# A two-block transformer step: first norm in pieces, small vectors issued earlier, output turned in more banks

### What is the reference?

```python
def _rmsnorm(x, g):                       # first block, eps 1e-6
    y = x * lax.rsqrt(jnp.mean(x * x, axis=-1, keepdims=True) + RMS_EPS)
    return y * g

# first block, layer 0
hn = _rmsnorm(x, norm1[0])
proj = hn @ nsa_w_in                      # 1024 -> 768 + 6*256 + 36 + 256
...                                       # mixers, memory attention, FFNs
# second block, its end
h = h + sqrelu_mlp(rmsnorm(h, norm_ff_g), w_ff1, w_ff2)
return rmsnorm(h, final_g)
```

### Which lines change?

Small vectors of the SP queue are issued behind the second panel, which is the input's second half, and no longer behind the first weight panel. `high` and `low` of the first norm, the input's copies and the first weight split are interleaved on ScalarE and VectorE; the gain columns are scaled right after their copy; the squares start between the splits, and PE takes the row sums after the fourth product tile (`NBANK - 1`) and not after the second. Four weight panels are split ahead of the first root, and not three. At the end, the last square is added by VectorE and not by GpSimd; the second half row's turns go to banks 4, 6, 7 and the first output bank, three of them ahead of the row sums; VectorE takes out all first half rows and ScalarE all second ones.

```diff
--- before.py
+++ after.py
@@ -852,7 +852,9 @@
         n2f = deferred(xT, (yT,), ("final_g_2", 0), [acc_a], eps_col=1, colr=rcol[:, 0:TT])
         out_sb = blk(0, 4, D)
 
-        out_tiles = [(tile("va"[i % 2]), i % TT, i // TT) for i in range(2 * TT)]
+        out_tiles = [(tile("va"[i // TT]), i % TT, i // TT) for i in range(2 * TT)]
+        for (t, _, _), b in zip(out_tiles[TT:], (4, 6, 7, out_tiles[0][0].bank)):
+            t.bank = b
 
 
         nread = 0
@@ -914,7 +916,7 @@
                     sp.wait_ge(*panels[p["n"] - NSLOT]["until"])
                 for dst, src in p["parts"]:
                     sp.dma_start(dst, src).then_inc(landed[p["slot"]], 16)
-                if p["n"] == 2:
+                if p["n"] == 1:
                     sp.wait_ge(rows_clear, 1)
                     for dst, src in vec_dmas[1::2]:
                         sp.dma_start(dst, src).then_inc(vec_in, 16)
@@ -956,10 +958,10 @@
                         link(ms(qscale[gg * HD:gg * HD + HD, gp * 3 + r:gp * 3 + r + 1], HD ** -0.5 / slopes[h]))
             pool.nop().then_inc(consts, 1)
 
-            def sums(dn):
+            def sums(dn, kn=None):
 
                 u = dn["a0"]
-                for k in range(1, dn["k"]):
+                for k in range(1, kn or dn["k"]):
                     for i, acc in enumerate(dn["accs"]):
                         pool.wait_ge(d_sq, dn["q0"] + k * len(dn["accs"]) + i + 1)
                         if u:
@@ -1082,7 +1084,7 @@
             sums(n2b)
             attention("xa")
             sums(n2c)
-            sums(n2f)
+            sums(n2f, KC - 1)
 
 
         @block.tensor
@@ -1239,7 +1241,7 @@
                                       (vb[:, POS:POS + 2 * CS], rows[0:2 * CS, 2, :])])
                 turned(t, [(bank[t.bank][:, tt * P:tt * P + P], x_panels[tt // 2]["v"][:, tt % 2, k * P:k * P + P]) for tt in range(TT)])
             pe.wait_ge(consts, 1)
-            gemm(nsa_q, n1a, n1a, 1)
+            gemm(nsa_q, n1a, n1a, NBANK - 1)
             gemm(cmp_jobs)
             arrived(mem_panel)
             for k, t in enumerate(mem_tiles):
@@ -1645,11 +1647,20 @@
             gemm(wxo_jobs)
             gemm(ff1_jobs, n2c, n2c)
             split_sum(ff2_halves, 2 * FT)
-            for n, (t, tt, kh) in enumerate(out_tiles):
+            def turned_out(t, tt, kh):
                 pe.wait_ge(d_hi, n2f["c"] + 4 * kh + 4)
-                if n == TT:
-                    row_sums(n2f)
-                turned(t, [(bank[t.bank][:, k * P:k * P + P], yT[:, kh * 4 + k, tt * P:tt * P + P]) for k in range(4)])
+                for k in range(4):
+                    last = nc.tensor.transpose(bank[t.bank][:, k * P:k * P + P], yT[:, kh * 4 + k, tt * P:tt * P + P], ident[:])
+                last.then_inc(acc_full, 1)
+
+            for t, tt, kh in out_tiles[0:TT]:
+                opened(t)
+                turned_out(t, tt, kh)
+            for t, tt, kh in out_tiles[TT:-1]:
+                turned_out(t, tt, kh)
+            row_sums(n2f)
+            read_out(pe, [out_tiles[0][0]])
+            turned_out(*out_tiles[-1])
 
 
         @block.scalar
@@ -1682,7 +1693,7 @@
             def high(dn, k):
 
                 if k == 0 and dn is n1a:
-                    act.wait_ge(cols_ready, 1)
+                    read_out(act, [vec_tile])
                 A(dn["dst"][0][:, k, 0:dn["n"]], dn["src"][:, k, 0:dn["n"]], ACT.Identity, scale=dgain(dn, k)).then_inc(d_hi, 1)
 
             def square(dn, k):
@@ -1804,16 +1815,33 @@
             for dst, src in vec_dmas[0::2]:
                 act.dma_start(dst, src).then_inc(vec_in, 16)
             exp_ln()
-            for k, t in enumerate(x_tiles):
-                if t.eng == "a":
-                    copy_out(t, xT[:, k, :], bank[t.bank][:])
+
+            def taken(k):
+                copy_out(x_tiles[k], xT[:, k, :], bank[x_tiles[k].bank][:])
+
+            def scaled(k):
+                read_out(act, [x_tiles[k]])
+                high(n1a, k)
+
+            taken(1)
+            taken(3)
+            scaled(0)
+            scaled(1)
+            taken(5)
             split_to(0)
-            for k, t in enumerate(x_tiles):
-                read_out(act, [t])
-                high(n1a, k)
+            scaled(2)
+            scaled(3)
+            taken(7)
+            for k in range(4, KC):
+                scaled(k)
+            split_to(1)
+            for k in range(4):
+                square(n1a, k)
             split_to(splits_until(AHEAD, 0))
-            for k in range(KC):
+            for k in range(4, KC):
                 square(n1a, k)
+            act.wait_ge(cols_ready, 1)
+            split_to(NBANK - 1)
             root(n1a).then_inc(d_root, 1)
             plain(nsa_q)
             for t, _, _, _, _ in cmp_jobs:
@@ -2336,17 +2364,24 @@
                         output(groups[i - TO_VALUES])
 
 
-            for k, t in enumerate(x_tiles[0:KC // 2]):
-                if t.eng == "v":
-                    copy_out(t, xT[:, k, :], bank[t.bank][:])
+            def taken(k):
+                copy_out(x_tiles[k], xT[:, k, :], bank[x_tiles[k].bank][:])
+
+            taken(0)
+            taken(2)
             tile_in(vec_tile)
             link(V.tensor_copy(cols[:, 0:POS + 2 * CS], bank[vec_tile.bank][:, 0:POS + 2 * CS]))
+            link(V.tensor_scalar(cols[:, 0:vec["final_norm"]], cols[:, 0:vec["final_norm"]], HS, None, ALU.mult))
             dve.nop().then_inc(evac_v, 1)
-            for k, t in enumerate(x_tiles):
-                if k >= KC // 2 and t.eng == "v":
-                    copy_out(t, xT[:, k, :], bank[t.bank][:])
+            taken(4)
+            low(n1a, 0)
+            low(n1a, 1)
+            taken(6)
+            split_to(0)
+            for k in range(2, KC):
+                low(n1a, k)
+            split_to(splits_until(AHEAD, 0))
             nf, nx, nb = (vec[n] for n in ("final_norm", "norm_mix_g_2", "sb_norm_g_2"))
-            V.tensor_scalar(cols[:, 0:nf], cols[:, 0:nf], HS, None, ALU.mult)
             V.tensor_scalar(cols[:, nx:nx + 4 * KC], cols[:, nx:nx + 4 * KC], HS, None, ALU.mult)
             link(V.tensor_scalar(cols[:, nb:nb + 4], cols[:, nb:nb + 4], HS, None, ALU.mult))
             V.tensor_tensor(cols[:, nx:nx + KC], cols[:, nx:nx + KC], cols[:, nf:nf + KC], ALU.mult)
@@ -2356,10 +2391,7 @@
             V.tensor_scalar(omu[:, 0:20], cols[:, vec["rw_mu"]:vec["rw_mu"] + 20], -1.0, 1.0, ALU.mult, ALU.add)
             V.tensor_scalar(omu[:, 20:21], MUC(20), -1.0, 1.0, ALU.mult, ALU.add).then_inc(cols_ready, 1)
             dve.wait_ge(cols_ready, 1)
-            split_to(0)
-            for k in range(KC):
-                low(n1a, k)
-            split_to(splits_until(AHEAD, 0))
+            split_to(NBANK - 1)
             def placed(n):
 
                 t, _, dst, v, c = cmp_jobs[n]
@@ -2916,6 +2948,10 @@
             hidden(2 * FT + FFT - 1)
             add_half(ff2_halves[0], None, FF_SCALE ** -2)
             add_half(ff2_halves[1], None, FF_SCALE ** -2)
+            u = n2f["a0"] + KC - 2
+            dve.wait_ge(d_sq, n2f["q0"] + KC)
+            dve.wait_ge(d_sum, u)
+            V.tensor_tensor(acc_a, acc_a, ntmp[:, u % 2, :], ALU.add).then_inc(d_sum, 1)
             dve.wait_ge(d_root, n2f["r"] + 1)
             for t, tt, kh in out_tiles:
                 if t.eng == "v":
```

### Where does the old version spend its time?

How to read it: one execution, slowest core, us unless ns; L and a number is a source line. 1 busy time by engine, 2 the same in 40 slices (tenths; PEclk the granted TensorE clock), 3 DMA queues, 4 the chain that set the end, 5 groups by cost and what they waited for, 6 DMA issues and landing times.

```text
span 2268.7 us, 36213 instructions
## 1 busy us (share of the span) xinstructions
PE 2104.8 (93%) x15475; PEld 1145.5 (50%) x15617; DVE 1138.3 (50%) x1754; ACT 826.7 (36%) x1344; POOL 275.5 (12%) x343
## 2 busy tenths in 40 slices
PE   6988889999999998799999999998998888999998
PEld 3656554444444344688744444554565435444444
DVE  3865763545432368665545445234537454655221
ACT  4334773323322663332243234323335335222122
POOL 2221331000000010222210000102012113000000
PEclk8998999999999999999999999998999999999999
DMA  5442002343222212000033332241320021323220
GB/s 132 125 140 75 2 1 57 112 111 93 97 98 86 90 56 75 21 22 4 3 87 99 110 95 102 93 139 57 112 75 20 19 75 38 112 93 111 94 92 37
DMA packets 203844, 173.61 MB, mean 77 GB/s; under 512 B 20416, under 2 KB 179332, under 8 KB 203684
## 3 DMA queue, kind: packets, MB, share of 16 engines
q1 hardware_dynamic: 202778, 170.34, 24.6%
q10 hardware_dynamic: 906, 0.96, 0.2%
HBM read 169.18 MB, written 2.10 MB: 75 GB/s over the span
## 4 chain that ended last, share of the span: by engine, by line
PE 79%; DVE 9%; ACT 6%; issue 3%; POOL 1%; SPq 1%; DMA 0%; POOLq 0%; ACTq 0%; DVEq 0%
PE banks L1117 45%; PE banks L1160 17%; PE banks L1408 4%; PE banks L1198 2%; ACT w_hi L1668 2%; POOL arena L967 1%; DVE w_lo L2199 1%; PE banks L1218 1%; PE banks L1420 1%; PE banks L1175 1%; PE banks L1597 1%; ACT arena L1773 1%; PE banks L1520 1%; ACT arena L2041 1%; DVE banks L2297 1%
## 5 line engine op out<-in xcount | busy, mean ns | idle before, releaser
L1117 PE MATMUL banks<-arena,w_hi 128*128 128x512 f16 (+3 forms) x2099 | 615.2, 374 | 5.5 <-DVE arena L2219 3.3
L2199 DVE TENSOR_TENSOR w_lo<-wring,w_hi 128x2048 bf16<-128x2048 f32 (+3 forms) x162 | 356.0, 2199 | 472.7 <-ACT w_hi L1668 468.9
L1668 ACT ACTIVATE w_hi<-wring 128x2048 f16<-128x2048 f32 (+3 forms) x162 | 294.8, 1822 | 461.6 <-PE banks L1160 266.2
L1117 PE MATMUL banks<-arena,w_lo 128*128 128x512 f16 (+1 forms) x1080 | 404.2, 374 | 3.4 <-issue 0.2
L1160 PE MATMUL banks<-arena,w_hi 128*128 128x512 f16 (+1 forms) x1178 | 354.9, 381 | 10.8 <-DVE xT L2276 4.4
L1117 PEld LDWEIGHTS banks<-arena,w_hi 128*128 128x128 f16 x2160 | 211.2, 98 | 251.8 <-DVE arena L2219 5.7
L967 POOL TENSOR_TENSOR arena<-arena,ntmp 128x512 f32<-128x512 f32 (+1 forms) x80 | 102.2, 1278 | 1268.6 <-ACT ntmp L1698 1263.1
L1117 PE MATMUL banks<-h_hi,w_hi 128*128 128x512 f16 (+1 forms) x624 | 240.0, 385 | 12.8 <-DVE h_lo L2219 8.6
L1117 PE MATMUL banks<-h_hi,w_lo 128*128 128x512 f16 (+1 forms) x624 | 239.1, 383 | 2.3 <-issue 0.2
L1160 PE MATMUL banks<-arena,w_lo 128*128 128x512 f16 x608 | 231.1, 380 | 2.0
L1117 PE MATMUL banks<-h_lo,w_hi 128*128 128x512 bf16 (+1 forms) x583 | 223.6, 384 | 0.0
(11 more groups left out here) (389 smaller groups left out, 2691.5 us busy)
## 6 DMA issues: line engine op xcount, KB each, us to landing
wring<-in_w_ffn_in SPq DMA_DIRECT2D x88, 512.0 KB, 5.0
wring<-in_w_ff SPq DMA_DIRECT2D x32, 1024.0 KB, 5.2
wring<-in_w_ffn_out SPq DMA_DIRECT2D x20, 1024.0 KB, 5.0
wring<-in_rw_w_in SPq DMA_DIRECT2D x11, 1024.0 KB, 5.2
wring<-in_w_in SPq DMA_DIRECT2D x11, 1024.0 KB, 5.2
wring<-in_nsa_w_in SPq DMA_DIRECT2D x7, 1024.0 KB, 5.3
wring<-in_w_mem_kv SPq DMA_DIRECT2D x4, 1024.0 KB, 5.1
wring<-in_w_o SPq DMA_DIRECT2D x4, 1024.0 KB, 5.1
```

Source lines behind the costliest of these rows:

```text
L1117: last = mm(v, p[0], p[1], start=(i == 0), stop=(i == len(prods) - 1))
L1668: A(w_hi[:, at[0] % NSPLIT, 0:w["size"]], wring[:, w["slot"], 0:w["size"]], ACT.Copy).then_inc(split_hi, 1)
L2199: V.tensor_tensor(w_lo[:, sl, 0:w["size"]], wring[:, w["slot"], 0:w["size"]], w_hi[:, sl, 0:w["size"]], ALU.subtract).then_inc(split_lo, 1)
```

### What were the times without the change?

| what | before |
|---|---|
| median of 3 runs | 2275.28 us (2270.05 to 2275.33) |
| profiled execution, its own time | 2270.67 us |
| span of its profile | 2268.7 us |
| PE busy in the span | 2104.8 us (93%) |
| DVE, ACT, POOL busy | 50%, 36%, 12% |
| PE busy from 9 to 24 us, 24 to 40 us | 7.88 of 15.00, 11.88 of 16.00 |
| PE busy from 40 to 60 us, 60 to 80 us | 19.66 of 20.00, 19.95 of 20.00 |
| DVE busy from 60 to 80 us, 80 to 100 us | 15.47 of 20.00, 19.24 of 20.00 |
| PE busy from 2256 us to the end | 4.44 of 12.70 |

### What happened to the run time?

About level: a run takes 0.35% less time than it did.

| what | before | after |
|---|---|---|
| median of 6 runs each | 2273.24 us (2270.05 to 2278.71) | 2263.57 us (2262.77 to 2265.22) |
| ratio after to before | | 0.9965 (95%: 0.9955 to 0.9975) |
| profiled execution, its own time | 2270.67 us | 2262.99 us |
| span of its profile | 2268.7 us | 2261.1 us |
| PE, DVE, ACT, POOL busy | 93%, 50%, 36%, 12% | 93%, 51%, 37%, 12% |

The kernel is faster: by 8.0 us as the ratio has it (5.7 to 10.2), and by 7.6 us between the two traced executions. The two medians lie 9.7 us apart, but the six runs of before spread over 8.7 us, three of them at 2270 to 2271 us and three at 2275 to 2279. The lines of the changed kernel's timeline that answer to the earlier trace rows are these (start us, us, engine, line, tiles, and in brackets the idle time before and what ended it).

What follows compares the result with a forecast made beforehand. PE is busy 93% of the span, so only its gaps at the two ends could be won: 8.5 us at the start plus 2.5 us at the end, 11 us in sum, giving 2264 us, range 2256 to 2270.

Steps and rivals of the forecast that it cites:

- The wait for the vectors: At the start, PE's 3.39 us standing for the small vectors' copies should go, the vectors being there when the fourth block is turned.
- The first product: At the start, PE's first product should come at about 18.4 instead of 23.84 us, 5.4 us earlier.
- the chain behind the last turn: Before the first product (3.72 us): shrinks, as first weight split and two norm pieces run between the copies; no separate size.
- The row sums: the step that failed: Behind four tiles the sums no longer wait 4.30 us for GpSimd and come near 41 us; net about 3 us more.
- some 2.5 us for a bank: At the start, PE's wait for a bank, set against the two more tiles behind PE when the first product is taken out.
- What follows: After the start, PE full to 80 us, then VectorE 19.24 of 20 us: released by PE's tiles, should shift with them.
- only the two ends could be won: Whole span: with PE busy 93%, only its gaps at the two ends can be won; the change acts on both.
- The end: Up to the first output copy, issued near 2259.2 instead of 2261.71; the copies' drain behind it stays; 2.5 us won.
- The two terms of the forecast: At the end: GpSimd's 1.26 us becomes a VectorE add near 0.7; three late turns leave the stretch after the root (most of 3.41).
- The way to slower that was named: First weights land after about 25 us, holding row sums and take-outs; VectorE's full stretch some 8 us later; 2281 us; slower 0.04.

### Why the time came out as it did, and where the prediction erred

The forecast was 2264 us, 11 us won: 8.5 at the start, 2.5 at the end. Measured were 2263.57 us, with 8.0 us won by the ratio and 7.6 between the traces: 4.65 at the start, 2.61 at the end, 0.34 between. The time was met more closely than the gain, and that is luck: the gain was put some 3 us too high, and it was subtracted from 2275.28, the median of three runs of before, where six of them gave 2273.24.

**Main cause.** The larger part is the order of the small vectors (the norms' gains and the like) in the SyncE queue. With this alone in the kernel before, the memory turns that close the first stage came 4.07 us earlier, where the whole change gives 4.65, and the run took 2266.85 us beside 2271.48, 3.0 to 9.5 us less by the ratio's interval. Put back alone in the changed kernel, the old order put the memory turns 3.22 us later (2.28 beside a second execution of the same start), and the run took 3.2 us more by the ratios. The queue's own rows show it. Before, with the first weight panel ahead of the sixteen small copies, the first of these held the queue for 3.28 us and the last was issued at 13.70:

```profile
1.78 3.43 SPq L916 DMA_DIRECT2D wring<-in_nsa_w_in  x2
5.26 3.28 SPq L920 DMA_DIRECT2D arena<-in_norm_mem  x1
8.59 0.37 SPq L920 DMA_DIRECT2D arena<-in_final_norm  x1
...
13.70 0.43 SPq L920 DMA_DIRECT2D cmp_w<-in_nsa_cmp_w  x1
```

After, the first took 0.35 us and the last was issued at 7.94; the weight panel, now behind them, was issued in time for its first use at 16.65 (its row gathers later panels too):

```profile
2.17 0.35 SPq L922 DMA_DIRECT2D arena<-in_norm_mem  x1
...
7.94 0.43 SPq L922 DMA_DIRECT2D cmp_w<-in_nsa_cmp_w  x1
8.42 41.26 SPq L918 DMA_DIRECT2D wring<-in_nsa_w_in  x14
16.65 1.04 ACT L1679 ACTIVATE w_hi<-wring 128x1024 f16<-128x1024 f32 x1
```

The Trainium skill's page "DMA: Bandwidth & Descriptors", section "Issuing engines are not separate DMA queues", calls the time that a sequencer needs to start a copy usually small beside the copy. For the last vector the rows agree: its issue took 0.43 us, and PE waited for it until 16.05. What counted was the sum: sixteen issues in one queue, the first of them standing 3.28 us, kept that copy from being issued until 13.70 us.

**The wait for the vectors.** The forecast said that PE's 3.39 us for them go. They fell to 1.20, for a last copy that ScalarE issued at 8.36 and that was waited for until 13.4. In the traced execution something that was not forecast came on top: before, the sixteen turns behind the 3.39 us wait ran at a granted clock of 0.53 of full speed, in 3.52 us; after, at 1.00, in 1.97 us. The Trainium skill's page "TensorE: Matmul & The Clock Gate", section "What's actually happening", has TensorE throttled to 1.2 GHz by default and released to 2.4 GHz by activity; these two traces agree, with 0.53 behind the longer wait and 1.00 behind the shorter. Two more executions with the changed kernel's start do not fit this: behind waits of 1.33 and 0.97 us, and with 1.00 in the profile's rows as well, the same turns took 3.54 and 3.42 us. So the faster turns are luck of the execution as far as these runs show, and why they differ is open. They are worth little in the changed kernel: with slow turns the first product came at 19.70 and 19.41, with fast ones at 19.20 and 19.06.

**The first product** was put at 18.4 us, 5.4 earlier. It came at 19.20, 4.64 earlier: right in kind, 0.8 us too much. Of the 5.4 us the forecast gave 3.39 to the wait, so about 2.0 to the chain behind the last turn, which the norm in pieces was to shorten. Measured, the vectors' turns started 2.61 us earlier. What the norm in pieces gave depends on the speed of the turns. Where they were fast, it is 0.72 us (19.92 with the vectors' order alone, 19.20 with the whole change). Where they were slow, the first product came at 23.84 in the kernel before and at 21.91 in the changed kernel with the old vectors' order, 1.93 earlier, of which 0.22 are an earlier start of the turns.

**The row sums: the step that failed.** The row sums are PE's sums of the squares, from which ScalarE's root makes the norm's factor. The forecast said that PE, with the sums behind four product tiles and not two, would then wait "some 2.5 us for a bank", and that the move would net about 3 us. It waited 6.32 us, for the low part of the fifth weight panel. ScalarE and VectorE come to that split only behind the root and the first casts, at 46.98 and 48.05 us, though both had been idle for 8.84 and 9.38 us. Behind the wait the mean granted clock was 0.54, mostly the lower level of 1.2 GHz, and eight products of the next tile ran at half speed, 0.43 us each and not 0.216. With the sums put back behind the second tile the memory turns came 1.20 us earlier, so the move cost 1.2 us where 3 were forecast. With the fifth panel split ahead of the root as well, the wait was 2.65 us, close to the 2.5, and the memory turns came 2.15 us earlier: the wait was sized for the bank alone, and a second one hid behind it. That is not the whole of the miss. Even then the memory turns came only 0.95 us earlier than with the sums behind two tiles (79.98 and 80.93): put back, the sums waited 3.51 us for GpSimd and not the 4.30 of the kernel before, so there was less to win. What the rest went to, beyond the scatter of about 1 us between executions, is not shown.

**What follows** was forecast to shift with PE's tiles, and did: 4.64 us at the first product, 4.65 at the memory turns, 4.99 at the output's first turn. The last 0.34 us are not put down to the change. From PE's first product behind the memory's norm (119.34 us before, 114.70 after) to the output's first turn, the seven traced executions took between 2133.7 and 2135.2 us, with 2134.4 before and 2134.0 after. That PE is busy 93% of the span does not mean, as the forecast has it, that only the two ends could be won: by the records PE stood 163.9 us before, and 20.6 of them lie in the first 60 us, 8.3 in the last 12.7. The change acts on the ends alone, so this did not bear on its time.

**The end** was forecast at 2.5 us and gave 2.61: 7.99 us from the first turn to the first output copy became 5.38, and the drain behind it stayed at 6.99. The two terms of the forecast hold by the rows. The last add of squares, on VectorE, ended 2.89 us after the first turn and not 3.51, 0.62 less; and from the first take-out behind the root to the first output copy it was 0.78 us (2253.33 to 2254.11) and not 2.74 (2258.97 to 2261.71), since three of the four late turns were done by then. With the old end alone put back it was 7.99 again, and the run took 2267.38 us, 2.5 above the changed kernel by the ratios.

In sum, by the marks at the end of the first stage: the vectors' order 4.07 us; the norm in pieces, with a fourth panel split early and the sums still behind two tiles, about 1.8 more (82.71 to 80.93); the sums behind four tiles 1.2 lost (80.93 to 82.13). Each comes from one traced execution. Between kernels with the same start the first product's start varied by some 0.6 us (19.06 to 19.70), and the memory turns stood at 82.13 in the changed kernel and at 83.07 with the old end put back, as 8 products ran at half speed behind the same wait in one and 13 in the other. So each size is good to about 1 us only, and the last two are hardly larger than that.

The way to slower that was named, the first weights landing after 25 us, did not come about: their split began at 16.65.

### What carries over to other kernels?

Look for the last copy that a first wait needs, and at when it was issued, not only at how long it flew: small copies behind a large one in the same queue can be the start's critical path. When a wait is moved, list everything that the engine needs behind it: the next one here was a weight split that stood later in two other engines' programs though they were idle. Count for a wait of TensorE also what the clock takes from the work behind it, and do not read a difference of about a microsecond from one execution: what the clock took differed by that much between two executions of the same start.

### What did the runs show of the hardware?

The issue of a small copy on the SyncE queue took 0.25 to 0.44 us each, but 3.28 and 3.29 us in the two kernels where it came right behind a weight panel issued while the input was still in flight; why that one stood is not shown by these runs.

Waits of TensorE of 2.65, 3.39 and 6.32 us were followed by products or turns at half speed. For how long differed: behind a wait of 6.31 to 6.32 us 8, 9 and 13 products ran at half speed in three executions. Behind short waits the turns came out either way: sixteen took 1.97 us behind 1.20 and 1.36 us, and 3.54 and 3.42 us behind 1.33 and 0.97 us, all at a granted clock of 1.00 in the profile. So the clock in the profile does not tell the speed of these turns.

These stretches of the changed kernel show the end of the 6.32 us wait and what follows, to the return of the full clock (stretch in us, length, busy us and instructions of PE, PEld, DVE, ACT and POOL, granted clock, DMA share, GB/s):

```profile
46.00:49.50 3.50, 0.07 (x1) 0.10 (x2) 2.50 (x4) 2.02 (x3) 0.00 (x0) 0.50 0.00 0
49.50:53.00 3.50, 3.50 (x10) 1.17 (x10) 2.42 (x4) 1.67 (x2) 0.00 (x0) 0.54 0.72 215
53.00:58.00 5.00, 5.00 (x25) 2.29 (x24) 3.07 (x3) 2.52 (x2) 0.00 (x0) 1.00 0.81 269
```
